# First query tile of a decoder trunk: smaller first loads, its high and low parts shared among three engines, products in the order of their operands

## Chip, cores and metric

One NeuronCore of a Trainium2 chip runs the whole program. The metric is the device time of one launch in microseconds. TensorE is called PE in the profile, its weight load PEld, VectorE DVE, ScalarE ACT, GpSimd POOL and SyncE SP; a q behind the name is the engine's queue.

## What is computed

One layer of a decoder trunk for 256 prompt tokens and 8 x 4 sample tokens, together T = 288 tokens of width 1024. Only the first step bears on this change:

```
z = x @ w_in        # one projection, 1024 -> 2816 columns (22 tiles of 128) and 24 gates
q_a, sb_kv, q_b, nsa_kv, win_kv = columns of z
o_A = stick_breaking(q_a, ...);  o_B = sparse attention(q_b, ...)
h = LayerNorm(alpha*x + concat(rms(o_A), rms(o_B)) @ w_out)
y = LayerNorm(alpha*h + PEER(h))      # routed experts, most of the time
```

## The kernel before

Every engine has its own instruction stream, written out by hand, and the streams meet only in semaphores. All big products are done in a split form: a float32 operand is cut into a high part (a rounded cast to fp32r) and a low part (value minus high part), and `parts` makes three products for each block of 128 input features: high weight with high x, high weight with low x, low weight with high x.

The projection takes the weights tile by tile: tile n holds 1024 columns of a 128-partition array (8 blocks `kd` of 128 input features by 128 output columns). SyncE loads the tiles into the four slots of `ring`; from tile 4 on it waits until the low part of the tile that held the slot is made (`part_lo`). For every tile ScalarE makes `w_hi` (`high`, L1225), then VectorE makes `w_lo` (`low`, L1606), then TensorE runs 24 products of 288 columns (`project`, L650 to L652) into one PSUM bank and signals `w_mm`; ScalarE copies the bank to `zT` (L1251), which counts `z_sb`. x is laid out as `xTs`, 8 blocks `c` of 128 features by 288 tokens, and is split once, in the first tile: `x_hi` by ScalarE (L1241), `x_lo` by VectorE (L1640).

The first tile (tile 0, the first 128 query columns) is special. Its first half comes in a DMA of its own (L439), and x in four DMAs of two blocks (two on ScalarE's queue, L1231, two on SyncE's, L442). ScalarE makes the first half of `w_hi`, x_hi block 0, the second half of `w_hi`, and then x_hi blocks 1 to 7. VectorE follows with `w_lo`, x_lo block 0, `w_lo`, and x_lo blocks 1 to 7. TensorE keeps itself busy until then with 13 products on zeros (`idle_bits`, L674) and takes the blocks in order, all three products of a block together. Behind the first tile the halves of tile 1 are made (L1244, L1245 on ScalarE, L1643, L1644 on VectorE), and TensorE starts tile 1 when the first half of its `w_lo` is there. GpSimd has nothing to do in this stretch; its next work waits until ten tiles are projected (L542).

Of the kernel before, what the change touches and what calls it, by code (L numbers as in the profile page):

```python
# [15 lines left out]
F32 = mybir.dt.float32  # L16
# [4 lines left out]
ALU = mybir.AluOpType  # L21
# [3 lines left out]
D = 1024  # L25
KD = D // 128
# [4 lines left out]
T = TP + NB * TS  # L31
# [103 lines left out]
def trunk(nc, xT, w_in, w_gate, w_out, w_q, keysT, uT, v, u_rows, w1, pe_cmp, w2, vecs, ln2_rows, cache_sb, cache_nsa,  # L135
# [3 lines left out]
    with ctx:  # L139
# [24 lines left out]
        ring = at("ring", [128, 4, D], at_ring)  # L164
# [16 lines left out]
        xTs = at("xTs", [128, KD, T], at_x)  # L181
# [250 lines left out]
        def _(sp):  # L432
# [3 lines left out]
                    sp.wait_ge(part_lo[n % 4], 2 * (n // 4))  # L436
                sp.dma_start(ring[:, n % 4, :], src).then_inc(full[n % 4], 16)

            sp.dma_start(ring[:, 0, 0:512], w_in[0][:, 0:512]).then_inc(x_in[0], 16)  # L439
            sp.dma_start(ring[:, 0, 512:D], w_in[0][:, 512:D]).then_inc(full[0], 16)  # L440
            for q in range(2, 4):
                sp.dma_start(xTs[:, 2 * q:2 * q + 2, :], xT[:, 2 * q:2 * q + 2, :]).then_inc(x_in[q], 16)  # L442
# [96 lines left out]
        def _(pool):  # L539
            nc.gpsimd.memset(idle_bits[:, :], 0.0).then_inc(zero_done, 1)  # L540
            pool.dma_start(pt[:, :], page_table).then_inc(pt_in, 16)
            pool.wait_ge(z_sb, 4 + 10)  # L542
            pool.dma_start(w1s[:, :, :, :], w1).then_inc(small_in, 16)
            pool.dma_start(pes, pe_cmp).then_inc(cmp_in, 16)
# [12 lines left out]
            for p in range(2):  # L557
                nc.gpsimd.tensor_copy(
                    cmpT[:, 2:2 + 2 * NB, :, :, 8 * p:8 * p + 8].rearrange("q (b g) k m a -> q b (g k m) a", g=2),
                    pages_in[:, :, p, :, :]).then_inc(cmp_laid, 1)  # L560
            pool.wait_ge(cmp_laid, 2)
            for n in range(PAGES):
                pool.dma_start(nsk[:, n, :], src(cache_nsa, n).rearrange("a p c -> (a p) c")).then_inc(nsk_in, 16)
            half_page = lambda n, c: src(cache_sb, n).rearrange("a p c -> (a p) c")[:, c:c + 512]
# [73 lines left out]
        def _(pe):  # L638
# [15 lines left out]
            def project(slot, x, bank, lows, between=lambda kd: None, kds=range(KD), x_low=None, width=T):  # L654


                for kd in kds:
                    if x_low is not None:
                        pe.wait_ge(x_low, kd + 1)
                    if kd % 4 == 0:  # L660
                        pe.wait_ge(lows[0], lows[1 + kd // 4])
                    ins = parts(slot, x[0][:, kd, 0:width], x[1][:, kd, 0:width], kd, bank, kd == 0, kd == KD - 1)
                    if kd % 4 == 3:
                        ins.then_inc(w_mm, 1)
                    between(kd)

            def halves(i, n):

                return part_lo[n % 4], 2 * i + (2 * (n // 4) + 1), 2 * i + (2 * (n // 4) + 2)


            pe.wait_ge(zero_done, 1)
            for _ in range(13):
                mm(ps[:, 7, :], idle_bits[:, 0:64].bitcast(BF16), idle_bits[:, :].bitcast(BF16), start=True, stop=True)  # L674

            x_parts, o_parts, h_parts = (x_hi, x_lo), (o_hi, o_lo), (h_hi, h_lo)
            with pe.Fori(0, 5) as i:
                for r in range(4):
                    pe.wait_ge(z_sb, 4 * i + r + 1)
                    project(r, x_parts, r, halves(i, r), x_low=None if r else x_l)  # L680
            for c in range(20, N_IN):
                pe.wait_ge(z_sb, c + 1)
                project(c % 4, x_parts, c % 4, halves(0, c))
# [70 lines left out]
            natural(2)  # L754
            pe.wait_ge(cmp_ready, 1)
            pe.wait_ge(cmp_in, 16 * (PAGES + 1))
            pe.wait_ge(cmp_laid, 2)
            pe.wait_ge(v_sb, 2)
            for part in range(3):
                compress(part)  # L760
# [15 lines left out]
            pe.wait_ge(sb_arg, 3)  # L776
            pe.wait_ge(sb_o, 2)
            for w in range(2):
                pe.wait_ge(k_in[w], 16 * 8)
                for hp in range(4):  # L780
                    for b in range(4 * w, 4 * w + 4):
                        mm(ps[b % 4 * 32:b % 4 * 32 + 32, w, 0:PAST], qs[:, hp, 32 * b:32 * b + 32],
                           ks[:, 2 * b:2 * b + 2, hp * 128:(hp + 1) * 128], start=hp == 0, stop=hp == 3)
                for hp in range(4):
                    ins = mm(ps[:, w, PAST:PAST + 32], qs[:, hp, 128 * w:128 * w + 128], zT[:, KA + hp, TP:T],
                             start=hp == 0, stop=hp == 3)
# [422 lines left out]
        def _(act):  # L1209
# [9 lines left out]
            def high(ring_slot, arrived, slot, half=None, used=None):  # L1219

                act.wait_ge(full[ring_slot], arrived)
                if used is not None:
                    act.wait_ge(w_mm, used)
                x = slice(0, D) if half is None else slice(half * D // 2, (half + 1) * D // 2)
                nc.scalar.copy(w_hi[slot][:, x], ring[:, ring_slot, x]).then_inc(part_hi, 2 if half is None else 1)  # L1225
# [1 line left out]
            def high_of(n, used=None):  # L1227
                high(*filled(n), place(n), used=used)

            for q in range(2):  # L1230
                act.dma_start(xTs[:, 2 * q:2 * q + 2, :], xT[:, 2 * q:2 * q + 2, :]).then_inc(x_in[q], 16)  # L1231
            act.sem_inc(z_sb, 4)
            log_and_exp = "natural_log_exp_and_others"
            nc.scalar.preload_act_table_set(log_and_exp)

            act.wait_ge(x_in[0], 32)
            nc.scalar.copy(w_hi[0][:, 0:512], ring[:, 0, 0:512]).then_inc(part_hi, 1)
            for c in range(KD):
                if c >= 2:
                    act.wait_ge(x_in[c // 2], 16)  # L1240
                nc.scalar.copy(x_hi[:, c, :], xTs[:, c, :]).then_inc(x_h, 1)  # L1241
                if c == 0:
                    high(0, 16, 0, 1)
            high(1, 16, 1, 0)  # L1244
            high(1, 16, 1, 1)  # L1245
            for n in range(2, 4):
# [345 lines left out]
        def _(dve):  # L1592
# [41 lines left out]
                dots[0] = j + 1  # L1634


            low(1, 0, 0, 0)
            for c in range(KD):
                dve.wait_ge(x_h, c + 1)
                V.tensor_tensor(x_lo[:, c, :], xTs[:, c, :], x_hi[:, c, :].bitcast(F32), ALU.subtract).then_inc(x_l, 1)  # L1640
                if c == 0:
                    low(2, 0, 0, 1)
            low(3, 1, 1, 0)  # L1643
            low(4, 1, 1, 1)  # L1644
            lows[0] = 2
# [739 lines left out]
```

## Time and profile before

| what | us |
|---|---|
| median of 3 runs | 1018.29 (1018.05 to 1018.43) |
| the profiled execution, its own time | 1017.82 |
| its span, first to last instruction | 1016.1 |
| launch and end around the span | 1.7 |
| start of the first product of tile 0 | 6.87 |
| start of the first product of tile 1 | 10.69 |
| mean granted clock of TensorE over the span | 0.996 |

The times inside the program count from the first instruction of the span. A row of the timeline gives start and duration, then engine, line and operation; a bracket tells how long the engine was idle before it and what released it. Where several instructions are merged (x7), the duration is that of all of them. The durations of single instructions overlap their successors a little, so seven casts of 0.43 us take 2.43 us. The granted clock is a share of 2.4 GHz.

### The profile page before, as it was taken

How to read it: one execution, taken by the hardware profiler on the slowest of the kernel's cores; microseconds unless marked ns; L12 is line 12 of the kernel's file. 1: busy time of each engine (PE TensorE's matmuls, PEld its weight loads, DVE VectorE, ACT ScalarE, POOL GpSimd, SP SyncE). 2: the span in 40 equal slices, each digit the busy share in tenths (PEclk: the TensorE clock that was granted, in tenths of full speed). 3: DMA queues.
4: the chain of work that ended last, by engine and by line, in shares of the span. 5: the costliest groups of instructions: out<-in, count | busy, mean ns of one | idle time of the engine just before them, and what ended most of it. 6: DMA issues, size and time to landing. Idle time of an engine off the chain costs nothing.

```text
span 1016.1 us, 21539 instructions
## 1 busy us (share of the span) xinstructions
PE 1005.5 (99%) x6603; PEld 891.5 (88%) x6603; DVE 825.8 (81%) x1834; ACT 547.3 (54%) x1040; POOL 363.1 (36%) x274
## 2 busy tenths in 40 slices
PE   9999999999999999999999999999999999999997
PEld 7997748999999999998888999988888888888875
DVE  5346577777899897889998699888888889999887
ACT  5436576553545444455556655455555555555553
POOL 0242300000088888888887884011111111111000
PEclk9999999999999999999999999999999999999999
DMA  8758889444588999998999967778888999899763
GB/s 286 261 213 273 277 282 315 151 134 143 189 217 206 240 334 308 318 346 269 277 262 293 236 133 191 246 251 276 311 297 301 310 322 319 306 306 300 261 219 124
DMA packets 124880, 261.75 MB, mean 258 GB/s; under 512 B 29168, under 2 KB 70144, under 8 KB 123520
## 3 DMA queue, kind: packets, MB, share of 16 engines
q1 hardware_dynamic: 91728, 204.60, 60.0%
q0 software_dynamic: 32816, 56.01, 20.7%
q10 hardware_dynamic: 288, 0.59, 0.2%
q8 instruction: 20, 0.33, 0.1%
q14 instruction: 28, 0.23, 0.1%
HBM read 236.83 MB, written 26.38 MB: 259 GB/s over the span
## 4 chain that ended last, share of the span: by engine, by line
PE 96%; DVE 2%; ACT 1%; DMA 0%; issue 0%; DVEq 0%; SPq 0%; ACTq 0%
PE ps L650 12%; PE ps L651 12%; PE ps L652 12%; PE ps L1168 11%; PE ps L1169 11%; PE ps L1170 11%; PE ps L1113 8%; PE ps L1115 4%; PE ps L1145 3%; PE ps L742 2%; PE ps L1039 1%; PE ps L894 1%; PE ps L873 1%; PE ps L861 1%; DVE w_lo L1606 1%; DMA ring<-in_w_in_dram 0%
## 5 line engine op out<-in xcount | busy, mean ns | idle before, releaser
L1606 DVE TENSOR_TENSOR w_lo<-ring,w_hi 128x512 fp32r<-128x512 f32 (+1 forms) x440 | 384.5, 878 | 109.1 <-ACT w_hi L1225 91.4
L1225 ACT CAST w_hi<-ring 128x512 fp32r<-128x512 f32 (+1 forms) x437 | 338.1, 774 | 75.1 <-PE ps L1170 54.4
L587 POOL DMA_INDIRECT gates<-spread_out,spread_at x128 | 241.8, 1889 | 128.7 <-DVE spread_out L2067 82.3
L650 PE MATMUL ps<-h_both,w_hi 128*128 128x256 f32 (+1 forms) x776 | 225.3, 290 | 0.3 <-issue 0.3
L651 PE MATMUL ps<-h_both,w_hi 128*128 128x256 f32 (+1 forms) x776 | 221.2, 285 | 0.0
L652 PE MATMUL ps<-h_both,w_lo 128*128 128x256 f32 (+1 forms) x776 | 220.1, 284 | 0.0
L1168 PE MATMUL ps<-w_hi,y_hi 128*128 128x512 f32 x496 | 193.2, 390 | 0.0
L1169 PE MATMUL ps<-w_hi,y_lo 128*128 128x512 f32 x496 | 193.0, 389 | 0.0
L1170 PE MATMUL ps<-w_lo,y_hi 128*128 128x512 f32 x496 | 193.0, 389 | 0.0
L650 PEld LDWEIGHTS ps<-h_both,w_hi 128*128 128x128 f32 x776 | 147.6, 190 | 1.3 <-issue 1.3
L651 PEld LDWEIGHTS ps<-h_both,w_hi 128*128 128x128 f32 x776 | 147.2, 190 | 0.0
L652 PEld LDWEIGHTS ps<-h_both,w_lo 128*128 128x128 f32 x776 | 145.8, 188 | 0.0
L1113 PE MATMUL ps<-h_both,w_hi 128*128 128x512 f32 x352 | 122.7, 392 | 0.0
L613 POOL DMA_INDIRECT vrow<-in_v_dram,expert x32 | 35.8, 1118 | 216.3 <-DVE sacc L2177 194.1
L1168 PEld LDWEIGHTS ps<-w_hi,y_hi 128*128 128x128 f32 x496 | 93.1, 188 | 20.5 <-DVE y_lo L2152 0.8
L1170 PEld LDWEIGHTS ps<-w_lo,y_hi 128*128 128x128 f32 x496 | 93.1, 188 | 19.3
L1169 PEld LDWEIGHTS ps<-w_hi,y_lo 128*128 128x128 f32 x496 | 93.1, 188 | 19.2
L1477 ACT ACTIVATE u_out<-ps 128x256 f32<-128x256 f32 x96 | 36.9, 385 | 119.6 <-PE ps L652 64.4
L1115 PE MATMUL ps<-h_both,w_lo 128*128 128x256 f32 x352 | 98.9, 281 | 0.0
L1113 PEld LDWEIGHTS ps<-h_both,w_hi 128*128 128x128 f32 x352 | 66.0, 188 | 14.7
L1550 ACT CAST y_hi<-a_in 128x256 fp32r<-128x256 f32 x92 | 37.5, 407 | 67.0 <-PE ps L1170 67.0
L1115 PEld LDWEIGHTS ps<-h_both,w_lo 128*128 128x128 f32 x352 | 66.4, 189 | 0.0
(404 smaller groups left out, 1482.9 us busy)
## 6 DMA issues: line engine op xcount, KB each, us to landing
ring<-in_uT_dram SPq DMA_DIRECT2D x128, 512.0 KB
ring<-in_v_dram SPq DMA_DIRECT2D x128, 512.0 KB
activations<-u_out SPq DMA_DIRECT2D x96, 128.0 KB
a_in<-activations SPq DMA_DIRECT2D x96, 128.0 KB, 4.2
ring<-in_w_in_dram SPq DMA_DIRECT2D x21, 512.0 KB
gates<-spread_out SPq DMA_DIRECT2D x8, 1024.0 KB, 9.1
ring<-in_w_q_dram SPq DMA_DIRECT2D x16, 512.0 KB
ks<-in_cache_sb_dram SPq DMA_DIRECT2D x16, 256.0 KB, 3.7
```

The costliest lines, as they stand in the source:

```text
L587: nc.gpsimd.indirect_dma_start(g_dram, bass.IndirectOffsetOnAxis(ap=spread_at[:, m:m + 1], axis=0), spread_out[:, m:m + 1], None, compute_ ...
L650: mm(out, hi, hi_, start=start, stop=False)
L651: mm(out, hi, lo_, start=False, stop=False)
L652: return mm(out, lo, hi_, start=False, stop=stop)
L1113: mm(ps[:, bank, :].rearrange("p (a t) -> p a t", a=2), w_hi[slot][:, block_], h_both[:, :, kd * T:kd * T + DT], start=kd == 0, stop=False)
L1115: ins = mm(ps[:, bank, DT:2 * DT], w_lo[slot][:, block_], h_hi[:, kd, 0:DT], start=False, stop=kd == KD - 1)
L1168: mm(out, hi, w_hi[slot][:, x], start=False, stop=False, skip_group_check=True)
L1169: mm(out, lo, w_hi[slot][:, x], start=False, stop=False, skip_group_check=True)
L1170: return mm(out, hi, w_lo[slot][:, x], start=False, stop=stop, skip_group_check=True)
L1225: nc.scalar.copy(w_hi[slot][:, x], ring[:, ring_slot, x]).then_inc(part_hi, 2 if half is None else 1)
L1550: nc.scalar.copy(y_hi[:, r % 2, :], a).then_inc(y_h, 1)
L1606: V.tensor_tensor(w_lo[slot][:, x], ring[:, ring_slot, x], w_hi[slot][:, x].bitcast(F32), ALU.subtract).then_inc(part_lo[ring_slot], 2 if ...
```

## The change

Tile 0 is written out by hand on all engines; nothing else of the program changes but the semaphore values that this shifts.

- Loads: the first half of the tile comes in two DMAs of 256 columns, and blocks 0 and 1 of x in one DMA each. SyncE and ScalarE issue one DMA more each.
- High parts: ScalarE makes `w_hi` in pieces of 256, 256 and 512 columns and x_hi of blocks 2, 3, 4 and 6; VectorE makes x_hi of blocks 0, 1, 5 and 7.
- Low parts: VectorE makes `w_lo` in pieces of 256, 256 and 512 columns and x_lo of blocks 0, 1, 5 and 7; GpSimd makes x_lo of blocks 2, 3, 4 and 6 (it counts `cmp_laid`, so later waits on that semaphore are 4 higher).
- TensorE: 8 products on zeros in place of 13, then the 24 products of tile 0 in an order written out by hand, each behind the wait for its own operand. `hh(c)`, `lh(c)` and `hl(c)` are high by high, high weight by low x, and low weight by high x. The loop over tiles loses its first pass to straight code, and the wait on `x_l` for each block.

```diff
--- before.py
+++ after.py
@@ -436,7 +436,8 @@
                     sp.wait_ge(part_lo[n % 4], 2 * (n // 4))
                 sp.dma_start(ring[:, n % 4, :], src).then_inc(full[n % 4], 16)
 
-            sp.dma_start(ring[:, 0, 0:512], w_in[0][:, 0:512]).then_inc(x_in[0], 16)
+            sp.dma_start(ring[:, 0, 0:256], w_in[0][:, 0:256]).then_inc(x_in[0], 16)
+            sp.dma_start(ring[:, 0, 256:512], w_in[0][:, 256:512]).then_inc(k_in[0], 16)
             sp.dma_start(ring[:, 0, 512:D], w_in[0][:, 512:D]).then_inc(full[0], 16)
             for q in range(2, 4):
                 sp.dma_start(xTs[:, 2 * q:2 * q + 2, :], xT[:, 2 * q:2 * q + 2, :]).then_inc(x_in[q], 16)
@@ -539,6 +540,9 @@
         def _(pool):
             nc.gpsimd.memset(idle_bits[:, :], 0.0).then_inc(zero_done, 1)
             pool.dma_start(pt[:, :], page_table).then_inc(pt_in, 16)
+            for c, made in ((2, 3), (3, 5), (4, 6), (6, 7)):
+                pool.wait_ge(x_h, made)
+                nc.gpsimd.tensor_tensor(x_lo[:, c, :], xTs[:, c, :], x_hi[:, c, :].bitcast(F32), ALU.subtract).then_inc(cmp_laid, 1)
             pool.wait_ge(z_sb, 4 + 10)
             pool.dma_start(w1s[:, :, :, :], w1).then_inc(small_in, 16)
             pool.dma_start(pes, pe_cmp).then_inc(cmp_in, 16)
@@ -558,7 +562,7 @@
                 nc.gpsimd.tensor_copy(
                     cmpT[:, 2:2 + 2 * NB, :, :, 8 * p:8 * p + 8].rearrange("q (b g) k m a -> q b (g k m) a", g=2),
                     pages_in[:, :, p, :, :]).then_inc(cmp_laid, 1)
-            pool.wait_ge(cmp_laid, 2)
+            pool.wait_ge(cmp_laid, 4 + 2)
             for n in range(PAGES):
                 pool.dma_start(nsk[:, n, :], src(cache_nsa, n).rearrange("a p c -> (a p) c")).then_inc(nsk_in, 16)
             half_page = lambda n, c: src(cache_sb, n).rearrange("a p c -> (a p) c")[:, c:c + 512]
@@ -670,14 +674,71 @@
 
 
             pe.wait_ge(zero_done, 1)
-            for _ in range(13):
+            for _ in range(8):
                 mm(ps[:, 7, :], idle_bits[:, 0:64].bitcast(BF16), idle_bits[:, :].bitcast(BF16), start=True, stop=True)
 
             x_parts, o_parts, h_parts = (x_hi, x_lo), (o_hi, o_lo), (h_hi, h_lo)
-            with pe.Fori(0, 5) as i:
+            def hh(c, start=False):
+                mm(ps[:, 0, 0:T], w_hi[0][:, c * 128:(c + 1) * 128], x_hi[:, c, :], start=start, stop=False)
+
+            def lh(c, stop=False):
+                return mm(ps[:, 0, 0:T], w_hi[0][:, c * 128:(c + 1) * 128], x_lo[:, c, :], start=False, stop=stop)
+
+            def hl(c):
+                mm(ps[:, 0, 0:T], w_lo[0][:, c * 128:(c + 1) * 128], x_hi[:, c, :], start=False, stop=False)
+
+            pe.wait_ge(x_h, 1)
+            pe.wait_ge(x_l, 1)
+            hh(0, start=True)
+            pe.wait_ge(x_l, 2)
+            hl(0)
+            pe.wait_ge(x_l, 3)
+            lh(0)
+            pe.wait_ge(x_l, 4)
+            hl(1)
+            pe.wait_ge(x_h, 2)
+            hh(1)
+            pe.wait_ge(x_h, 3)
+            hh(2)
+            pe.wait_ge(part_lo[0], 1)
+            hl(2)
+            pe.wait_ge(x_l, 5)
+            lh(1)
+            pe.wait_ge(cmp_laid, 1)
+            lh(2)
+            pe.wait_ge(x_h, 5)
+            hh(3)
+            hl(3)
+            pe.wait_ge(x_l, 6)
+            hh(5)
+            pe.wait_ge(x_h, 6)
+            hh(4)
+            pe.wait_ge(x_l, 7)
+            lh(5)
+            pe.wait_ge(cmp_laid, 2)
+            lh(3)
+            pe.wait_ge(x_h, 7)
+            hh(6)
+            pe.wait_ge(part_lo[0], 2)
+            for c in (4, 5, 6):
+                hl(c)
+            pe.wait_ge(x_l, 8)
+            hh(7)
+            hl(7)
+            pe.wait_ge(cmp_laid, 3)
+            lh(4)
+            pe.wait_ge(x_l, 9)
+            lh(7)
+            pe.wait_ge(cmp_laid, 4)
+            lh(6, stop=True).then_inc(w_mm, 2)
+
+            for r in range(1, 4):
+                pe.wait_ge(z_sb, r + 1)
+                project(r, x_parts, r, halves(0, r))
+            with pe.Fori(1, 5) as i:
                 for r in range(4):
                     pe.wait_ge(z_sb, 4 * i + r + 1)
-                    project(r, x_parts, r, halves(i, r), x_low=None if r else x_l)
+                    project(r, x_parts, r, halves(i, r))
             for c in range(20, N_IN):
                 pe.wait_ge(z_sb, c + 1)
                 project(c % 4, x_parts, c % 4, halves(0, c))
@@ -754,7 +815,7 @@
             natural(2)
             pe.wait_ge(cmp_ready, 1)
             pe.wait_ge(cmp_in, 16 * (PAGES + 1))
-            pe.wait_ge(cmp_laid, 2)
+            pe.wait_ge(cmp_laid, 4 + 2)
             pe.wait_ge(v_sb, 2)
             for part in range(3):
                 compress(part)
@@ -776,7 +837,7 @@
             pe.wait_ge(sb_arg, 3)
             pe.wait_ge(sb_o, 2)
             for w in range(2):
-                pe.wait_ge(k_in[w], 16 * 8)
+                pe.wait_ge(k_in[w], 16 + 16 * 8)
                 for hp in range(4):
                     for b in range(4 * w, 4 * w + 4):
                         mm(ps[b % 4 * 32:b % 4 * 32 + 32, w, 0:PAST], qs[:, hp, 32 * b:32 * b + 32],
@@ -1227,20 +1288,30 @@
             def high_of(n, used=None):
                 high(*filled(n), place(n), used=used)
 
-            for q in range(2):
-                act.dma_start(xTs[:, 2 * q:2 * q + 2, :], xT[:, 2 * q:2 * q + 2, :]).then_inc(x_in[q], 16)
+            act.dma_start(xTs[:, 0, :], xT[:, 0, :]).then_inc(x_in[0], 16)
+            act.dma_start(xTs[:, 1, :], xT[:, 1, :]).then_inc(k_in[1], 16)
+            act.dma_start(xTs[:, 2:4, :], xT[:, 2:4, :]).then_inc(x_in[1], 16)
             act.sem_inc(z_sb, 4)
             log_and_exp = "natural_log_exp_and_others"
             nc.scalar.preload_act_table_set(log_and_exp)
 
+            def x_high(c):
+                nc.scalar.copy(x_hi[:, c, :], xTs[:, c, :]).then_inc(x_h, 1)
+
             act.wait_ge(x_in[0], 32)
-            nc.scalar.copy(w_hi[0][:, 0:512], ring[:, 0, 0:512]).then_inc(part_hi, 1)
-            for c in range(KD):
-                if c >= 2:
-                    act.wait_ge(x_in[c // 2], 16)
-                nc.scalar.copy(x_hi[:, c, :], xTs[:, c, :]).then_inc(x_h, 1)
-                if c == 0:
-                    high(0, 16, 0, 1)
+            nc.scalar.copy(w_hi[0][:, 0:256], ring[:, 0, 0:256]).then_inc(x_h, 1)
+            act.wait_ge(k_in[0], 16)
+            nc.scalar.copy(w_hi[0][:, 256:512], ring[:, 0, 256:512]).then_inc(x_h, 1)
+            act.wait_ge(x_in[1], 16)
+            x_high(2)
+            act.wait_ge(full[0], 16)
+            nc.scalar.copy(w_hi[0][:, 512:D], ring[:, 0, 512:D]).then_inc(x_h, 1)
+            x_high(3)
+            act.wait_ge(x_in[2], 16)
+            x_high(4)
+            act.wait_ge(x_in[3], 16)
+            x_high(6)
+            act.sem_inc(part_hi, 2)
             high(1, 16, 1, 0)
             high(1, 16, 1, 1)
             for n in range(2, 4):
@@ -1634,12 +1705,35 @@
                 dots[0] = j + 1
 
 
-            low(1, 0, 0, 0)
-            for c in range(KD):
-                dve.wait_ge(x_h, c + 1)
+            def x_high(c):
+                V.tensor_copy(x_hi[:, c, :], xTs[:, c, :]).then_inc(x_l, 1)
+
+            def x_low(c, made):
+                dve.wait_ge(x_l, made)
                 V.tensor_tensor(x_lo[:, c, :], xTs[:, c, :], x_hi[:, c, :].bitcast(F32), ALU.subtract).then_inc(x_l, 1)
-                if c == 0:
-                    low(2, 0, 0, 1)
+
+            def w_low(first, last):
+                x = slice(first * 128, last * 128)
+                return V.tensor_tensor(w_lo[0][:, x], ring[:, 0, x], w_hi[0][:, x].bitcast(F32), ALU.subtract)
+
+            dve.wait_ge(x_in[0], 32)
+            x_high(0)
+            dve.wait_ge(x_h, 1)
+            w_low(0, 2).then_inc(x_l, 1)
+            x_low(0, 1)
+            dve.wait_ge(k_in[1], 16)
+            x_high(1)
+            dve.wait_ge(x_h, 2)
+            w_low(2, 4).then_inc(part_lo[0], 1)
+            x_low(1, 4)
+            dve.wait_ge(x_in[2], 16)
+            x_high(5)
+            x_low(5, 6)
+            dve.wait_ge(x_h, 4)
+            w_low(4, 8).then_inc(part_lo[0], 1)
+            dve.wait_ge(x_in[3], 16)
+            x_high(7)
+            x_low(7, 8)
             low(3, 1, 1, 0)
             low(4, 1, 1, 1)
             lows[0] = 2
```

## Rows read from the trace of the kernel before

**Rows 1.** The page of the profile: busy time of each engine over the whole span.

```profile
PE 1005.5 (99%) x6603; PEld 891.5 (88%) x6603; DVE 825.8 (81%) x1834; ACT 547.3 (54%) x1040; POOL 363.1 (36%) x274
```

**Rows 2.** All waits of TensorE over the span: total us, times, longest.

```profile
PE ps L674 <- POOL idle_bits L540: 1.2, 1, 1.2
PE ps L650 <- DVE x_lo L1640: 1.2, 2, 0.9
...
PE ps L650 <- DVE w_lo L1606: 0.2, 1, 0.2
```

**Rows 3.** Timeline of TensorE, 1.2 to 10.9 us: start, us, engine, line.

```profile
1.25 4.67 PE L674 MATMUL ps<-idle_bits 128*128 128x512 bf16 x13 [1.25 <-POOL idle_bits L540]
...
4.64 0.79 PEld L674 LDWEIGHTS ps<-idle_bits 128*128 128x128 bf16 x4 [0.28 <-issue]
...
6.87 0.39 PE L650 MATMUL ps<-x_hi,w_hi 128*128 128x288 f32 x1 [0.95 <-DVE x_lo L1640]
...
10.69 0.37 PE L650 MATMUL ps<-x_hi,w_hi 128*128 128x288 f32 x1
```

**Rows 4.** Timeline of ScalarE, first 12 us.

```profile
4.91 0.62 ACT L1237 CAST w_hi<-ring 128x512 fp32r<-128x512 f32 x1 [1.74 <-DMA ring<-in_w_in_dram]
...
6.02 0.62 ACT L1225 CAST w_hi<-ring 128x512 fp32r<-128x512 f32 x1 [0.16 <-DMA ring<-in_w_in_dram]
6.55 2.43 ACT L1241 CAST x_hi<-xTs 128x288 fp32r<-128x288 f32 x7
9.00 1.14 ACT L1225 CAST w_hi<-ring 128x512 fp32r<-128x512 f32 x2
10.34 1.05 ACT L1225 CAST w_hi<-ring 128x1024 fp32r<-128x1024 f32 x1 [0.20 <-DMA ring<-in_w_in_dram]
11.62 1.05 ACT L1225 CAST w_hi<-ring 128x1024 fp32r<-128x1024 f32 x1 [0.23 <-DMA ring<-in_w_in_dram]
```

**Rows 5.** Timeline of VectorE, first 16 us.

```profile
5.56 0.69 DVE L1606 TENSOR_TENSOR w_lo<-ring,w_hi 128x512 fp32r<-128x512 f32 x1 [5.56 <-ACT w_hi L1237]
6.17 0.45 DVE L1640 TENSOR_TENSOR x_lo<-xTs,x_hi 128x288 fp32r<-128x288 f32 x1
...
7.28 2.66 DVE L1640 TENSOR_TENSOR x_lo<-xTs,x_hi 128x288 fp32r<-128x288 f32 x7
9.86 1.28 DVE L1606 TENSOR_TENSOR w_lo<-ring,w_hi 128x512 fp32r<-128x512 f32 x2
```

**Rows 6.** DMA issues of stretches around 1.8 and 2.8 us: KB, us to landing.

```profile
xTs<-in_xT_dram ACTq DMA_DIRECT2D x1, 288.0 KB, 4.9
xTs<-in_xT_dram SPq DMA_DIRECT2D x1, 288.0 KB, 5.2
...
xTs<-in_xT_dram SPq DMA_DIRECT2D x1, 288.0 KB, 5.4
```

**Rows 7.** Window inside the projection: us, busy of PE, PEld, DVE, ACT, POOL, clock, DMA share, GB/s.

```profile
30.00:40.00 10.00, 10.00 (x77) 10.00 (x77) 3.68 (x3) 4.27 (x7) 0.00 (x0) 1.00 0.51 157
```

**Rows 8.** GpSimd's two copies at 65 us and VectorE beside them: durations min/median/max, timeline.

```profile
L558 POOL COPY cmpT<-pages_in x2: 1899/2424/2949, 65.0 to 66.8; 128x2048 f32<-128x2048 f32 x2
...
65.00 4.79 POOL L558 COPY cmpT<-pages_in 128x2048 f32<-128x2048 f32 x2 [3.27 <-DMA pages_in<-in_cache_cmp_dram]
...
66.81 1.23 DVE L1606 TENSOR_TENSOR w_lo<-ring,w_hi 128x1024 fp32r<-128x1024 f32 x1 [1.97 <-ACT w_hi L1225]
...
L1653 DVE COPY cmpT<-zT x8: 252/266/1960, 68.0 to 71.2; 64x128 f32<-64x128 f32 x8
```

**Rows 9.** Groups by line and shape: total busy us, mean ns of one.

```profile
L1678 DVE CAST lb_hi<-lb 128x768 fp32r<-128x768 f32 x4 | 2.2, 560 | 0.1
...
L548 POOL MEMSET qs_flat<- 128x1056 f32 x1 | 1.0, 1029 | 0.0
```

**Rows 10.** Window of 1 us and TensorE's timeline where the granted clock falls.

```profile
155.00:156.00 1.00, 1.00 (x6) 1.00 (x7) 0.57 (x2) 1.00 (x7) 0.00 (x0) 0.50 1.14 347
...
153.13 2.01 PE L916 MATMUL ps<-con,picked 128*128 128x16 f32 x16
```

## Prediction

> **What bounds the kernel now.** I read the busy times first: TensorE is at work for 99% of the span [rows 1], so only what makes it idle, or slower, can be given back. Then all its waits: 1.2 us behind the zeros at the very start, 1.2 us for `x_lo` in two waits, 0.2 us for `w_lo`, and little else anywhere [rows 2]. The start is therefore the place that this change aims at, and it is small. TensorE works on zeros from 1.25 to 5.92 us, starts tile 0 at 6.87 and tile 1 at 10.69 [rows 3]. From there to the end of the projection it has no wait worth a row. What happens in tile 0 matters only through the moment at which tile 1 starts: that is the number to forecast, and its shift should reach the end unchanged, since the later waits hang on TensorE's own products.
>
> Now who sets that moment. Tile 0 is 24 products of 288 columns; inside the projection 77 run in 10 us [rows 7], 0.13 us each, so 3.1 to 3.2 us in all, and 10.69 - 6.87 = 3.8 us are used. Tile 1 needs three things: tile 0 done, the weights of tile 1 landed and cast, and their low part. ScalarE casts tile 1's two halves from 9.00 us, straight after the last cast of x [rows 4]. VectorE is busy with `x_lo` from 7.28 to 9.94 and makes the two halves of tile 1's `w_lo` from 9.86, so the first is there at 9.86 + 0.69 = 10.55 [rows 5], and TensorE starts 0.14 us later. VectorE's list of work is the limit here, TensorE's own products come out at the same time.
>
> The third limit is less visible. ScalarE waits for the DMA of tile 2 until 10.34 and of tile 3 until 11.62 [rows 4]: 1.28 us apart, or 524 KB at 410 GB/s. The loads stand in one queue, so tile 1 landed near 10.34 - 1.28 = 9.06 at the latest, and by the cast's row no later than 9.00. No rearrangement of tile 0 brings it much earlier, since the change moves the same bytes ahead of it.
>
> **The change part by part.**
>
> *Loads.* The first step needs 278 KB in place of 557 KB. They landed by 4.91 [rows 4]; 279 KB less at 410 GB/s is 0.7 us, so they should be there between 4.2 and 4.9, I take 4.3. The rest comes as before: block pair 2-3 of x at 1.34 + 4.9 = 6.2, pair 4-5 at 1.80 + 5.2 = 7.0, pair 6-7 at 2.25 + 5.4 = 7.65 [rows 6], the second half of the weights at 6.0 [rows 4]. One more issue per queue delays the later issues by about 0.45 us each, but they were waiting behind a full queue for 4 to 5 us, so this is hidden; if the cover were gone it would cost its 0.45. Rows of half the length could cost some rate: zero to 0.15 us on the landing of tile 1.
>
> *ScalarE.* Before: 8 casts of x and 1,024 columns of weights. After: pieces of 256, 256 and 512 columns and 4 casts of x. With 0.62 us for 512 and 0.35 for a cast of x behind another (2.43 / 7) it loses four casts, 1.4 us, and has x_hi 2 at 6.7, the last weights at 7.25, x_hi 3 at 7.65, 4 at 8.0 and 6 at 8.4. It is then free before tile 1 lands: its cast of tile 1 still starts at 9.0, so the first half is there at 9.6 as before.
>
> *VectorE.* It gives up four `x_lo` (4 x 0.38 = 1.5 us) and takes four casts of x. 768 columns take 0.56 us [rows 9] where the subtraction of 288 takes 0.45 [rows 5], so a cast of 288 takes about 0.3, and 1.0 us comes back. Its total is almost what it was, but it starts at 4.3 in place of 5.56. Undisturbed it has `w_lo` complete at 8.5, x_hi 7 at 8.75 and x_lo 7 at 9.25, and then waits for ScalarE's 9.6. Tile 1's first low half is ready at 9.65 + 0.65 = 10.3, TensorE starts tile 1 at 10.4: **0.3 us earlier** than now. More cannot come out, because the landing of tile 1 then sets it.
>
> *GpSimd.* Four subtractions of 288 columns, for which the trace has no row. Its copy of 2,048 columns takes 1.90 us alone [rows 8], 0.93 ns a column; a fill takes 0.97 [rows 9]. One operand's worth gives 0.35 us as the lower bound with its fixed part. Two operands read one after the other give 0.6. With the slower copy, 2.95 us for 2,048 [rows 8], and twice the operands I get 0.85 to 0.95 as the upper bound. I take 0.6: the operand count is what differs from the copy's row.
>
> *The two together.* This is where I expect the gain to go. GpSimd's second copy starts at 66.84 while VectorE runs a subtraction from 66.81 to 68.04, and takes 2.95 in place of 1.90 us; the row of VectorE's own copies shows one of 1.96 us among seven of 0.26, and it is the one from 68.0 on, that ends at 69.9, just after GpSimd's at 69.8 [rows 8]. First one engine stood, then the other, each for the other's whole instruction less about 0.15 us. (The Trainium skill, page "SBUF — State Buffer", section "Who interferes with whom", has this as an exclusive lock on a port pair that VectorE's second input shares with GpSimd. The rows agree. By it the time is that of the taking of turns below; without it, that of 10.4.) In the new tile 0 every VectorE instruction is either a subtraction of two SBUF operands or such a cast, and GpSimd's four fall into its busiest stretch.
>
> Taking turns, each instruction holding the way for its duration less 0.15: VectorE's first five steps end by 6.6. GpSimd's block 2 runs 6.75 to 7.35, x_hi 5 from 7.2, x_lo 5 from 7.55, GpSimd's block 3 from 7.85, `w_lo` (512 columns) from 8.3, GpSimd's block 4 from 8.85, x_hi 7 from 9.3, GpSimd's block 6 from 9.45, x_lo 7 from 9.9, and tile 1's low half from 10.2 to 10.9. TensorE starts tile 1 at 11.0, **0.3 us later** than the 10.69 of now. Its own tile 0 is over at about 10.6, since the last operands come at 10.05 (block 6) and 10.35 (x_lo 7) and one or two products are left behind them.
>
> *TensorE.* Five products on zeros fewer cost nothing as such. Its waits are in order, so a late operand holds back all products listed behind it; behind GpSimd's third and fourth results stand only three and one. The straight code for tiles 0 to 3 and the dropped waits on `x_l` lie under products that already run without a gap, zero. Behind tile 1 everything has slack: w_lo of tile 2 is made from 11.5 to 12.7 and needed at 11.0 + 3.2 = 14.2. SyncE's load of tile 4 waits for `w_lo` of tile 0, at 9.0 instead of the 7.3 at which `x_lo` followed it, and ScalarE can use it from 11.62 + 1.05 = 12.7 on [rows 4]; 3.7 us lie between, and a tile takes 1.28 us of transfer behind tiles 2 and 3. TensorE needs it only four tiles after tile 0. GpSimd's old work starts after ten tiles, far behind.
>
> The sum: the profiled execution took 1017.82, of which 1016.1 are span and 1.7 lie around it; plus 0.3 gives 1018.1. The median of the runs shown is 0.47 above the profiled one, so the forecast is 1018.29 + 0.3 = **1018.6 us**.
>
> **The rivals.**
>
> A. *The two engines do not disturb each other here* (the operations differ from those at 65 us, or GpSimd's fit into the gaps). For it: VectorE has real gaps near 6.7 and 9.3, and its subtraction at 66.8 kept its usual 1.23 us. Against it: two stalls in one place, in both directions. Time: tile 1 at 10.4, 1018.0.
>
> B. *GpSimd is slower than 0.6 us or loses its turns.* Each further 0.1 us in its subtraction moves tile 1 by 0.3 to 0.4; at the upper bound of 0.95 that is +0.3 + 1.2 = +1.5, or 1019.8. If VectorE always goes first, tile 1's halves included, GpSimd's last two run from 11.1 on, tile 0 ends at 12.4 and tile 1 starts 1.7 us late: 1020.0. This rival is on the other side, slower by over 0.2%, once a subtraction takes about 1.15 us or more: then 1018.29 + 0.3 + 3.5 x 0.55 is past 1020.3. The bounds above speak against so much, but no row shows this operation.
>
> C. *The clock stays low or falls.* The products on zeros (512 columns) started 0.42 us apart until 4.64 us, after eight of them, which is the 1.2 GHz level, and then twice as fast, four weight loads within 0.79 us [rows 3]. Now the zeros stop just there, and products come thinly until about 7.5. The trace has a fall in the middle: to 0.50 in 155 to 156 us, after sixteen products of only 16 columns from 153.13 [rows 10]. In tile 0 the products have 288 columns, and at the low level they take 0.24 us each, which fills most of the thin stretch anyway, so they would end by 10.8 to 11.2. Only if the low level lasts into tile 1, for as long as the eight products on zeros took (3.4 us), does it cost half of that: +0.3 + 1.7 = +2.0, or 1020.3. The Trainium skill, "TensorE: Matmul & The Clock Gate", section "HAM oscillation — how this bites in real kernels", has gaps in TensorE's work bring the lower clock back; rows 10 agree that it can fall while the kernel runs.
>
> D. *The change does nothing*: the loads' landing keeps all in place, 1018.3. It lies between the forecast and A and is counted with these.
>
> **How the numbers follow.** Taking turns near +0.3 (0.0 to +0.8): 0.45. A: 0.27. B up to 1020.0: 0.16, beyond: 0.04. C: 0.05. Something unseen, such as a fall of the clock that moves with the phase of later stages (the one at 155 us stretches eight small products), 0.03 to either side. The range has to hold A and most of B: from 1017.8 to 1020.0. A difference of 0.2% is 2.04 us, about what a measurement of this kernel can tell from no change. Faster by that is not reachable by the tile, which has 0.3 to give: 0.03. Slower by that: the far end of B and of C, 0.07. Within: 0.90.
>
> **What would show it.** Step 1: VectorE's cast of x block 0 starts near 4.3 and TensorE's first real product before 5.2, in place of 6.87. Step 2: ScalarE's cast of tile 1 still starts near 9.0. Step 3: GpSimd's four subtractions, alone 0.6 us, last 0.6 to 1.2 in the profile, and some VectorE instructions of tile 0 are longer than their usual 0.3, 0.45 and 0.69 by the same sort of amount. Step 4: the first product of tile 1 starts at 11.0; at 10.4 rival A is right, at 12 or later rival B. The prediction is wrong if GpSimd's instruction has a cost outside these bounds, if tile 1 lands far from 9.0, or if the granted clock after tile 1 differs from before.

## The result, and the profile after

The changed kernel is slower, by little but clear of noise. Over 12 runs of each on the same chips its median is 1020.93 us (1018.58 to 1022.48) against 1018.17 us (1016.37 to 1023.22) for the kernel before; the ratio is 1.0028, with a 95% interval of 1.0018 to 1.0039, so about 2.9 us. The forecast was 1018.6 us, with a range from 1017.8 to 1020.0. The profiled execution took 1021.37 us and its span is 1019.7 us, 3.6 us longer than before.

All of it is there before the projection ends. One row per kernel fixes this: the gate products, the first work behind the last tile of the projection, start at 78.1 us before and at 81.9 us after (before first).

```profile
L687 PE MATMUL ps<-xTs,wg x16: 406/406/430, 78.1 to 78.8; 128*32 128x288 f32 x16
```

```profile
L748 PE MATMUL ps<-xTs,wg x16: 406/406/430, 81.9 to 82.7; 128*32 128x288 f32 x16
```

TensorE's waits over the span of the changed kernel, which answer to [rows 2]: the wait for `w_lo` rose from 0.2 to 1.4 us, and one of 1.4 us for a cast of x is new.

```profile
PE ps L682 <- ACT x_hi L1299: 1.4, 1, 1.4
PE ps L654 <- DVE w_lo L1677: 1.4, 2, 1.3
```

These rows do not say where the 3.6 us went. The 1.3 us of the `w_lo` wait lie at 176.85 us, in the output projection, behind the gates; the wait for the cast lies inside tile 0 (7.82) and stands against 1.0 us of waits for `x_lo` that are gone. The timeline of TensorE [rows 3] tells more:

```profile
1.25 3.60 PE L678 MATMUL ps<-idle_bits 128*128 128x512 bf16 x8 [1.25 <-POOL idle_bits L541]
4.54 0.61 PE L682 MATMUL ps<-x_hi,w_hi 128*128 128x288 f32 x1
...
6.01 0.36 PE L682 MATMUL ps<-x_hi,w_hi 128*128 128x288 f32 x1
7.82 0.40 PE L682 MATMUL ps<-x_hi,w_hi 128*128 128x288 f32 x1 [1.44 <-ACT x_hi L1299]
...
12.54 0.93 PE L685 MATMUL ps<-x_lo,w_hi 128*128 128x288 f32 x3
13.26 0.45 PE L654 MATMUL ps<-x_hi,w_hi 128*128 128x288 f32 x1
13.50 0.45 PE L655 MATMUL ps<-x_lo,w_hi 128*128 128x288 f32 x1
```

The first real product starts at 4.54 in place of 6.87, as the change intends. Tile 1 starts at 13.26 in place of 10.69, 2.57 us late. And its products start 0.24 us apart, not 0.13: the granted clock is at the 1.2 GHz level. ScalarE shows the landings [rows 4] and VectorE and GpSimd the new list of work [rows 5]:

```profile
7.33 0.43 ACT L1299 CAST x_hi<-xTs 128x288 fp32r<-128x288 f32 x1 [2.22 <-DMA xTs<-in_xT_dram]
...
9.93 1.14 ACT L1286 CAST w_hi<-ring 128x512 fp32r<-128x512 f32 x2 [0.64 <-DMA ring<-in_w_in_dram]
```

```profile
7.90 0.92 DVE L1709 CAST x_hi<-xTs 128x288 fp32r<-128x288 f32 x1 [1.66 <-DMA xTs<-in_xT_dram]
8.86 0.97 DVE L1713 TENSOR_TENSOR x_lo<-xTs,x_hi 128x288 fp32r<-128x288 f32 x1
9.75 1.27 DVE L1717 TENSOR_TENSOR w_lo<-ring,w_hi 128x512 fp32r<-128x512 f32 x1
10.95 0.90 DVE L1709 CAST x_hi<-xTs 128x288 fp32r<-128x288 f32 x1
11.88 0.46 DVE L1713 TENSOR_TENSOR x_lo<-xTs,x_hi 128x288 fp32r<-128x288 f32 x1
...
7.85 3.83 POOL L545 TENSOR_TENSOR x_lo<-xTs,x_hi 128x288 fp32r<-128x288 f32 x4 [5.71 <-ACT x_hi L1299]
```

Three things are to be seen. Block 2 of x is there at 7.33 in place of 6.2 and tile 1's weights at 9.93 in place of 9.0. While GpSimd runs (7.85 to 11.68) VectorE's four instructions take 0.92, 0.97, 1.27 and 0.90 us, 0.52 to 0.62 us more than the 0.30, 0.45, 0.69 and 0.30 of the same instructions alone; the next, after 11.68, takes 0.46 again. And the granted clock fell, as the windows of 1 us show (columns as in [rows 7]):

```profile
9.00:10.00 1.00, 0.76 (x6) 0.52 (x5) 1.00 (x2) 0.36 (x2) 1.00 (x2) 0.78 1.01 414
10.00:11.00 1.00, 0.97 (x3) 0.62 (x3) 1.00 (x2) 1.00 (x2) 1.00 (x2) 0.50 0.91 373
...
16.00:17.00 1.00, 1.00 (x8) 1.00 (x7) 0.95 (x1) 0.00 (x0) 0.00 (x0) 0.81 0.69 262
```

From 13.26 to the gates is 68.6 us, where the kernel before needs 67.4 from its 10.69: 1.2 us lost to the low level behind the start of tile 1.

### The profile page after: what moved, and what is told of

Read it like the earlier page. It is cut to its first block, busy times and chain, and to the rows that moved or that the text cites. A ratio compares the mean times of both kernels' runs of the same rounds, so it can differ in the third digit from the quotient of the medians.

```text
span 1019.7 us, 21525 instructions
## 1 busy us (share of the span) xinstructions
PE 1007.2 (99%) x6598; PEld 893.3 (88%) x6598; DVE 827.8 (81%) x1835; ACT 546.1 (54%) x1037; POOL 367.1 (36%) x278
## 4 chain that ended last, share of the span: by engine, by line
PE 92%; SPq 3%; DVE 2%; DMA 1%; ACT 0%; issue 0%; DVEq 0%; ACTq 0%
PE ps L654 12%; PE ps L655 12%; PE ps L656 12%; PE ps L1229 11%; PE ps L1231 11%; PE ps L1230 11%; PE ps L1174 8%; PE ps L1176 4%; SPq L463 3%; PE ps L1206 3%; PE ps L803 2%; DMA ring<-in_w_out_dram 1%; PE ps L1100 1%; DVE w_lo L1677 1%; DMA xTs<-in_xT_dram 1%; PE ps L1120 0%
```

## The experiments

Each kernel ran for five rounds beside the kernel before. The experiments ask how the 3.8 us at the gates divide between three causes: GpSimd and VectorE stopping each other (turns), the later landing (loads), and the granted clock. Five undo one part of the change or more, three put one part alone into the kernel before. Each kernel has one profiled execution; its start of tile 1 and of the gates are of that execution, the medians are of all.

**The subtractions given back to VectorE.**

```diff
-            for c, made in ((2, 3), (3, 5), (4, 6), (6, 7)):      # GpSimd
-                pool.wait_ge(x_h, made)
-                nc.gpsimd.tensor_tensor(x_lo[:, c, :], ...).then_inc(cmp_laid, 1)
+            # the same four in VectorE's list, counting the same semaphore:
+            # blocks 2, 5, 3, w_lo 4 to 7, casts of 7, then 4, 7, 6
```

> The changed kernel with GpSimd's four subtractions given back to VectorE; loads, casts and TensorE's order stay. Turns theory (GpSimd and VectorE stop each other in the first tile): VectorE's instructions are back to 0.3, 0.45, 0.42 and 0.69 us, its list ends about 1.0 us earlier though it has four instructions more, and tile 1 starts near 12.2 in place of 13.26. Loads theory (the late landing of x blocks 2-3 and of tile 1 sets everything): tile 1 starts at 13.0 or later all the same. Clock theory: the granted clock falls near 9.8 us whoever subtracts, and most of the loss stays.

Median 1020.18 us, ratio 1.0025 (1.0016 to 1.0033). VectorE's instructions are back to their usual length, so the turns are gone. But in this execution x's blocks 2 and 3 landed only at 8.63, tile 1 started at 13.84, and the clock was low from before 8 us to 14 us:

```profile
8.63 0.43 ACT L1296 CAST x_hi<-xTs 128x288 fp32r<-128x288 f32 x1 [3.70 <-DMA xTs<-in_xT_dram]
...
9.81 0.46 DVE L1710 TENSOR_TENSOR x_lo<-xTs,x_hi 128x288 fp32r<-128x288 f32 x1
...
12.48 3.55 DVE L1674 TENSOR_TENSOR w_lo<-ring,w_hi 128x512 fp32r<-128x512 f32 x4
...
13.84 0.44 PE L651 MATMUL ps<-x_hi,w_hi 128*128 128x288 f32 x1
```

The 12.2 expected of the turns theory did not come, but VectorE's list did get shorter by what that theory said. Counted from the landing of block 2, tile 1's low half starts after 12.48 - 8.63 = 3.85 us here, and after 12.25 - 7.33 = 4.92 us in the changed kernel: 1.07 us less. The late landing takes that back, and then TensorE is the late one, for at the low level tile 0's products run 0.24 us apart until 13.84. The run also shows that the landing of the new loads is not only later but varies: ScalarE's first cast behind a wait for x starts at 7.33, 7.33, 7.79 and 8.63 in four profiles. With the old loads the three profiles that have such a wait show 6.11, 6.20 and 6.22.

**The old loads in the changed kernel.**

```diff
-            sp.dma_start(ring[:, 0, 0:256], ...); sp.dma_start(ring[:, 0, 256:512], ...)
+            sp.dma_start(ring[:, 0, 0:512], w_in[0][:, 0:512]).then_inc(x_in[0], 16)
-            act.dma_start(xTs[:, 0, :], ...); act.dma_start(xTs[:, 1, :], ...); act.dma_start(xTs[:, 2:4, :], ...)
+            for q in range(2):
+                act.dma_start(xTs[:, 2 * q:2 * q + 2, :], xT[:, 2 * q:2 * q + 2, :]).then_inc(x_in[q], 16)
```

> The changed kernel with the loads of before: half a tile of weights in one DMA and x in four DMAs of two blocks. Loads theory: x blocks 2-3 are there at 6.2 again in place of 7.33 and tile 1's weights at 9.0 in place of 9.93; tile 1 starts 0.9 us earlier, near 12.3. Turns theory alone: the landing gives back 0.3 us at most, since the shared instructions still come one behind the other. Clock theory: TensorE's gap from 6.3 to 7.8 closes, and the clock may stay high; then 1.3 to 2 us come back.

Median 1018.90 us, ratio 1.0016 (1.0005 to 1.0027). Tile 1 starts at 12.04, the gates at 79.4, 2.5 us earlier than in the changed kernel, with the clock at 1.00 throughout. Everything lands as in the kernel before (6.22 and 9.02), so this is the very case that the prediction walked through for the turns: it had GpSimd's block 2 start at 6.75 and tile 1's low half at 10.2.

```profile
6.22 0.43 ACT L1297 CAST x_hi<-xTs 128x288 fp32r<-128x288 f32 x1 [0.71 <-DMA xTs<-in_xT_dram]
...
7.00 0.79 DVE L1706 CAST x_hi<-xTs 128x288 fp32r<-128x288 f32 x1
7.82 0.94 DVE L1710 TENSOR_TENSOR x_lo<-xTs,x_hi 128x288 fp32r<-128x288 f32 x1
8.69 1.28 DVE L1714 TENSOR_TENSOR w_lo<-ring,w_hi 128x512 fp32r<-128x512 f32 x1
9.89 0.90 DVE L1706 CAST x_hi<-xTs 128x288 fp32r<-128x288 f32 x1
10.83 0.46 DVE L1710 TENSOR_TENSOR x_lo<-xTs,x_hi 128x288 fp32r<-128x288 f32 x1
11.21 4.69 DVE L1674 TENSOR_TENSOR w_lo<-ring,w_hi 128x512 fp32r<-128x512 f32 x5
...
6.74 3.89 POOL L544 TENSOR_TENSOR x_lo<-xTs,x_hi 128x288 fp32r<-128x288 f32 x4 [4.60 <-ACT x_hi L1297]
```

GpSimd starts at 6.74, tile 1's low half at 11.21: 1.0 us later than the walk had it. The order of turns is the predicted one; each round is longer. GpSimd's four take 3.89 us, 0.97 a round. The granted clock stayed at 1.00 here with 8 products on zeros.

**13 products on zeros in the changed kernel.** `for _ in range(8)` becomes `range(13)`.

> The changed kernel with 13 products on zeros in place of 8. Clock theory: the denser start keeps the granted clock at 1.00 through the first 20 us, and the 1.3 us that tile 1 loses at the low level plus about 0.2 us at the end of tile 0 come back, 1.5 us in all. Turns and loads theories: tile 0 still ends near 12.7 to 13, and tile 1 starts within 0.3 us of 13.26.

Median 1020.34 us, ratio 1.0024 (1.0014 to 1.0033). The clock theory held in the profile: the granted clock is 1.00 through the first 20 us, tile 1 starts at 13.10, 0.16 us earlier, and the gates at 80.5, 1.4 us earlier.

```profile
7.81 0.40 PE L682 MATMUL ps<-x_hi,w_hi 128*128 128x288 f32 x1 [0.75 <-ACT x_hi L1299]
...
13.10 0.37 PE L654 MATMUL ps<-x_hi,w_hi 128*128 128x288 f32 x1 [0.16 <-DVE w_lo L1677]
```

In the medians this does not show: the ratios are 1.0024 here and 1.0028 for the changed kernel, and the intervals overlap.

**The kernel before with the new loads alone.** Its edit is the new loads of the change, with ScalarE waiting for each piece before the same casts as before.

> The kernel before with the new loads alone. Loads theory: the first cast starts 0.8 us earlier, but x blocks 2-3 and the weights of tile 1 land about 0.9 to 1.1 us later, so ScalarE casts tile 1 from about 9.9 and TensorE starts it 0.5 to 0.9 us later than 10.69. Otherwise the landing of tile 1 stays at 9.0 and tile 1 starts within 0.2 us of 10.69.

Median 1020.05 us, ratio 1.0023 (1.0013 to 1.0032). The first cast starts 0.34 us earlier, block 1 and the second weight half wait, and ScalarE reaches tile 1 at 9.82:

```profile
4.57 0.62 ACT L1240 CAST w_hi<-ring 128x512 fp32r<-128x512 f32 x1 [0.92 <-DMA ring<-in_w_in_dram]
...
6.68 0.62 ACT L1226 CAST w_hi<-ring 128x512 fp32r<-128x512 f32 x1 [1.16 <-DMA ring<-in_w_in_dram]
...
7.79 2.10 ACT L1246 CAST x_hi<-xTs 128x288 fp32r<-128x288 f32 x6 [0.16 <-DMA xTs<-in_xT_dram]
9.82 1.14 ACT L1226 CAST w_hi<-ring 128x512 fp32r<-128x512 f32 x2
```

Tile 1 starts at 11.36, 0.67 us late, as the loads theory expected; the second half of the weights came 0.66 us later than 6.02. The granted clock was 1.00. The gates start at 78.7. The median is up by more than that (2.3 us), which the last part of this section takes up.

**The kernel before with 8 products on zeros.** `range(13)` becomes `range(8)`, and nothing else.

> The kernel before with 8 products on zeros in place of 13. Clock theory: the gap from 4.8 to 6.9 us lets the granted clock stay at or fall to the low level, products of tile 0 or 1 run at 0.24 us for some microseconds, and the end of the projection comes 1 to 2 us later than 78.1. If a thin start alone does not do it and it takes the longer gaps of the changed kernel, the projection ends at 78.1 within 0.2 and the time is that of before.

Median 1019.27 us, ratio 1.0021 (1.0012 to 1.0030). This is the part whose price the prediction put at nothing.

```profile
1.25 3.24 PE L674 MATMUL ps<-idle_bits 128*128 128x512 bf16 x8 [1.25 <-POOL idle_bits L540]
6.72 0.39 PE L650 MATMUL ps<-x_hi,w_hi 128*128 128x288 f32 x1 [2.23 <-DVE x_lo L1640]
...
7.64 0.61 PE L650 MATMUL ps<-x_hi,w_hi 128*128 128x288 f32 x1 [0.26 <-DVE x_lo L1640]
8.04 0.45 PE L651 MATMUL ps<-x_lo,w_hi 128*128 128x288 f32 x1
8.28 0.45 PE L652 MATMUL ps<-x_hi,w_lo 128*128 128x288 f32 x1
```

```profile
7.00:8.00 1.00, 0.74 (x4) 0.51 (x4) 1.00 (x4) 1.00 (x4) 0.00 (x0) 0.71 1.04 428
8.00:9.00 1.00, 1.00 (x5) 1.00 (x5) 1.00 (x4) 0.97 (x4) 0.00 (x0) 0.50 0.99 397
```

The clock was high for the first three products, behind an idle gap of 2.23 us it fell during 7 to 8 us, and the products of blocks 1 to 4 ran 0.24 us apart. The operands of tile 0 come as before, in this execution even 0.15 us earlier (6.72), but now TensorE is the late one; tile 1 starts at 11.95, the gates at 79.2, 1.1 us late.

**The kernel before with GpSimd's four subtractions alone.**

```diff
+            for c in (2, 3, 4, 6):                      # GpSimd
+                pool.wait_ge(x_h, c + 1)
+                nc.gpsimd.tensor_tensor(x_lo[:, c, :], ...).then_inc(cmp_laid, 1)
-            for c in range(KD):                         # VectorE
+            for c in (0, 1, 5, 7):
```

> The kernel before with x_lo of blocks 2, 3, 4 and 6 made by GpSimd; loads, casts, zeros and the order of products stay. Turns theory with 0.6 us for each of GpSimd's four and no overlap: VectorE's subtractions beside them take up to 0.6 us more, and tile 1 starts 0.75 us later than 10.69, near 11.4. If the two overlap, VectorE is relieved of four subtractions and tile 1 starts near 10.4.

Median 1019.75 us, ratio 1.0023 (1.0014 to 1.0031).

```profile
8.28 0.46 DVE L1649 TENSOR_TENSOR x_lo<-xTs,x_hi 128x288 fp32r<-128x288 f32 x1 [0.61 <-ACT x_hi L1250]
8.95 0.77 DVE L1649 TENSOR_TENSOR x_lo<-xTs,x_hi 128x288 fp32r<-128x288 f32 x1 [0.21 <-ACT x_hi L1250]
9.64 4.77 DVE L1615 TENSOR_TENSOR w_lo<-ring,w_hi 128x512 fp32r<-128x512 f32 x4
...
7.33 4.26 POOL L544 TENSOR_TENSOR x_lo<-xTs,x_hi 128x288 fp32r<-128x288 f32 x4 [5.19 <-ACT x_hi L1250]
```

GpSimd's four take 4.26 us where VectorE makes a block in 0.38. Its last result, block 6, comes at 11.6, TensorE then has blocks 6 and 7 to do, and tile 1 starts at 12.54, the gates at 79.8: 1.7 us late, against 0.75 expected of the turns. TensorE takes the blocks in order, so what set tile 1 is the last of GpSimd's results and not VectorE's list; the granted clock was 1.00. That half of the `x_lo` was taken from VectorE helped nobody, since the work came back through another engine more slowly and under the same lock.

**All three taken back, and the same with 8 products on zeros.** What remains of the change is the casts shared between ScalarE and VectorE and the order of the products.

> The changed kernel with all three suspects taken back: VectorE makes GpSimd's low parts, the loads are those of before, 13 products on zeros. What stays is the sharing of the casts between ScalarE and VectorE and the products in the order of their operands. All theories together: tile 1's weights land at 9.0, VectorE's list ends at about 10.3 to 10.6, tile 1 starts between 10.7 and 11.3 with the clock at 1.00 throughout, and the time is within 0.6 us of the kernel before. If it is more than 1 us slower, a fourth cause is open.

> As the kernel with all three taken back, but with 8 products on zeros. If the clock falls only behind the long gap that the small loads made, it stays at 1.00 here and the two kernels agree within 0.3 us in the profile. If 8 products on zeros are too few by themselves, tile 1 runs at the low level and the projection ends 1 to 2 us later.

```profile
10.97 0.38 PE L650 MATMUL ps<-x_hi,w_hi 128*128 128x288 f32 x1 [0.23 <-DVE w_lo L1671]
```

```profile
5.00:10.00 5.00, 4.59 (x19) 3.86 (x20) 4.84 (x15) 3.56 (x9) 0.00 (x0) 0.77 1.04 413
```

With 13 products on zeros (first row): median 1017.93 us, ratio 1.0006 (0.9994 to 1.0017), no difference from the kernel before. Tile 1 starts at 10.97, the gates at 78.3. No fourth cause of size is left. With 8 (second row): 1018.01 us, ratio 1.0009 (1.0000 to 1.0018), tile 1 at 11.22, the gates at 78.5; the clock did fall (0.77 over 5 to 10 us) though TensorE's longest wait there was 0.71 us, so it takes no long gap made by the loads, but here most of the low stretch lay under products that waited for operands anyway, and neither expectation for it (no fall, or 1 to 2 us) came true.

All kernels side by side (before, then the changed one):

| kernel | tile 1 | gates | clock falls in 4 to 20 us | ratio of medians |
|---|---|---|---|---|
| before, 13 zeros | 10.69 | 78.1 | no | 1 |
| before, new loads | 11.36 | 78.7 | no | 1.0023 |
| before, 8 zeros | 11.95 | 79.2 | yes | 1.0021 |
| before, GpSimd's four | 12.54 | 79.8 | no | 1.0023 |
| changed | 13.26 | 81.9 | yes | 1.0028 |
| changed, VectorE subtracts | 13.84 | 81.3 | yes | 1.0025 |
| changed, old loads | 12.04 | 79.4 | no | 1.0016 |
| changed, 13 zeros | 13.10 | 80.5 | no | 1.0024 |
| changed, all three back | 10.97 | 78.3 | no | 1.0006 |
| the same with 8 zeros | 11.22 | 78.5 | yes | 1.0009 |

The medians say that each of the three parts alone makes the kernel slower and that without all three it is not; they do not add up (2.3, 2.1 and 2.3 us alone, 2.9 together), so the division into shares below is one of the profiles.

**What the runs vary by.** The times of one kernel spread more than its first microseconds do: the kernel before has 1015.9 to 1020.0 in 35 runs of one session. The profiles show one place where executions differ, the output projection. There TensorE waits for the `w_lo` of one output weight tile, 0.2 us in the kernel before [rows 2], but 1.3 us in the changed one, 1.9 in the kernel with the new loads, 2.4 with 13 zeros, 3.1 and 3.8 in the two kernels with the subtractions and the loads taken back; in the last of these the chain that ended last goes through SyncE's clears of the gate table and the load behind them:

```profile
161.55 4.17 SPq L462
165.82 7.35 DMA ring<-in_w_out_dram
173.25 1.05 ACT w_hi L1282
174.40 1.24 DVE w_lo L1671
```

In the four with waits of 1.9 us or more the clock is low afterwards, 0.66 or 0.67 over 175 to 180 us. The kernel before had its fall at 155 us [rows 10] instead. So a profile's whole span, and a median of a dozen runs to a lesser degree, holds some 1 to 3 us from this place, and the start of the gates is the cleaner measure of the first tile, though of one execution only. Whether a kernel's shift makes the bad case there likelier, as the kernel with the new loads suggests (0.6 us at the gates, 2.3 in the median), stays open.

## Why the prediction was wrong, step by step

Three terms of the sum failed: the landing of the loads, put at 0 to 0.15 us; the products on zeros, put at nothing; and the taking of turns, which was walked out to 11.0 for the start of tile 1 where the landings that it assumed gave 12.04. In the profiles these parts of the change cost 1.1, 1.4 and 1.1 us at the gates.

- *TensorE bounds, and only the start of tile 1 counts*: held for the stretch up to the gates, where the whole 3.8 us arise. It missed that the products of tile 1 could themselves be slower.
- *Loads*: the first landing was right (VectorE's cast of block 0 at 4.08, the first product at 4.54), the later ones were wrong. The prediction kept the landings but for 0 to 0.15 us, arguing that the later issues wait behind a full queue. Blocks 2 and 3 of x landed at 7.33, not 6.2, and tile 1's weights at 9.93, not 9.0. With the old loads and everything else as changed tile 1 starts 1.2 us earlier, 1.06 if the kernel with 13 zeros is taken so that both have the high clock. The 16 DMA engines were as busy as the prediction assumed, but moved fewer bytes in that time (before first; the last two columns are their busy share and GB/s):

```profile
4.00:5.00 1.00, 1.00 (x4) 0.39 (x3) 0.00 (x0) 0.09 (x1) 0.00 (x0) 1.00 1.06 409
```

```profile
4.00:5.00 1.00, 1.00 (x3) 0.29 (x2) 0.79 (x3) 0.69 (x2) 0.00 (x0) 1.00 1.03 348
```

Over 2 to 9 us it is 368 against 349 GB/s, with 144 of 1124 packets under 2 KB before and 678 of 1372 after. That points to the shorter rows, but it makes up only some 0.3 us of transfer (7 us x 19 GB/s at 410), and how the rest divides between shorter rows, the later issue and the order in which the queues are served was not measured apart.
- *ScalarE*: its list did get shorter, and it waited for tile 1's landing as forecast (0.64 us), only later.
- *GpSimd's subtraction at 0.6 us*: close. No run has it alone. VectorE's instructions are stretched by 0.52 to 0.62 us each, 0.49 to 0.60 with the old loads; and in the kernel before with GpSimd's four, the first three of them end 0.65 to 0.67 us behind the VectorE instruction in front (7.66 to 8.33, 8.74 to 9.40, 9.72 to 10.37).
- *The taking of turns*: the mechanism was right, mis-sized by 1.0 us. The prediction took 0.15 us off every hold, from the two handovers at 65 us, and reached 10.2 for tile 1's low half; with the landings as assumed it came at 11.21. GpSimd's four ran at 0.97 us a round, about its full 0.6 plus VectorE's start-to-start time (0.38 for a subtraction of 288 columns), so nothing is to be taken off. The Trainium skill, "SBUF — State Buffer", section "Who interferes with whom", calls the pair exclusive and leaves no part to both; the eight stretched instructions of two profiles agree. Rival A, no disturbance, is excluded. Rival B is not what happened either, though tile 1 started behind the 12 us that the prediction named as its sign: the instruction costs what was assumed, and without the late landing and the fall of the clock tile 1 starts at 12.04 for the longer rounds alone, 10.97 with VectorE subtracting.
- *TensorE, "five products on zeros fewer cost nothing as such"*: wrong. In the kernel before they are worth 1.1 us at the gates, in the changed one 1.4, in the one with the other two parts taken back 0.2. Rival C had the mechanism and nearly its price (1.7 of its own), but with a chance of 0.05. Its argument was that at the low level the products of tile 0 only fill a thin stretch and end by 10.8 to 11.2; in the kernel before with 8 zeros they ended at 11.95, and in the changed kernel the low level reached into tile 1. The late landing is not what makes the clock fall: it fell with the old loads too (two kernels with 8 zeros) and stayed up with the new ones under 13. With 8 zeros it fell in four of five profiles, with 13 in none of five. What spared the fifth, the changed kernel with the old loads, stays open.
- The sum at the gates, by differences between profiles: 0.2 for what stays with all three taken back (78.3), 1.1 for GpSimd's subtractions (79.4, the changed kernel with the old loads, clock at 1.00), 1.1 for the landing (80.5, 13 zeros), 1.4 for the clock (81.9), together 3.8. The forecast had 0.3 in all, and its range ended 0.9 us short of the median. The sign came from the turns, which alone would have given it; the two causes that make up most of the shift it had put at nothing or nearly nothing.

## What to carry to other kernels

Before work is given to GpSimd, look at what VectorE runs at that moment: if both read SBUF in the ways seen here, their times add and nothing is shared. Before products on zeros are cut, look at what keeps TensorE dense until its real work is; here five of them, 1.4 us of nothing (until 5.92 in place of 4.49), were worth more than a microsecond in two kernels and 0.2 in a third. And a load split to bring the first operand earlier pushes back all that stands behind it: weigh the first use against the last one, which here set the end.

A version that these runs point to was not measured: old loads, 13 zeros, ScalarE casting all of x but block 0, VectorE starting with that one cast. It could start tile 1 at 10.4 at the earliest, 0.3 us before 10.69 (an estimate from rows: landing 9.0, cast 0.62, subtraction 0.65, 0.14 to TensorE), which is below what the runs tell apart.

## What the runs showed of the hardware that was not expected

- The granted clock fell after a gap of 2.23 us and three products (7 to 8 us, kernel with 8 zeros), and was low through work at full density until 10.6, a price of 1.1 us for a gap that came before any operand was ready. In another kernel with 8 zeros it fell as well (0.86 in 7 to 8 us, 0.50 in 8 to 11) behind no wait longer than 0.71 us.
- A DMA of x issued on ScalarE's queue at 1.81 us, third behind two of 144 KB, took 5.5 us to land, where one issued at 1.34, second behind one of 288 KB, took 4.9 [rows 6]; in the kernel with the new loads alone it took 6.0, and 6.8 with VectorE subtracting.
- An engine that waits for the shared way shows no idle time in the profile: the wait stands inside the duration of its instruction (0.97 for a subtraction of 0.45). Only the comparison of durations of one form shows it.
